# Storing each streamed weight block as 256 rows of 4 KB instead of 128 padded rows of 8 KB

**Trace summary.** One profiled execution on the slowest core, in us unless ns is written; L12 is line 12 of the kernel. 1 busy time (PEld: TensorE's weight loads), 2 busy tenths in 40 slices (PEclk: granted clock), 3 DMA queues, 4 the chain that ended last, 5 costly groups with the idle time before them and its releaser, 6 DMA issues.

```text
span 441.1 us, 7305 instructions; the slowest of 8 cores (439.2 to 441.1 us)
## 1 busy us (share of the span) xinstructions
PE 366.1 (83%) x2321; PEld 268.2 (61%) x2321; DVE 296.5 (67%) x413; ACT 243.1 (55%) x300; POOL 34.3 (8%) x90
## 2 busy tenths in 40 slices
PE   1384999987666999989999978957929999999992
PEld 0132679855435777768776355744617878878771
DVE  0426678775416887787886546756767789798854
ACT  1104572663306788787874235516335997888842
POOL 8630007300000000000000000000000000000000
PEclk9985999999956999999999758969986999999998
DMA  7999999999999999999999999999999999999981
GB/s 199 325 341 322 352 337 336 347 318 334 343 340 338 341 343 343 336 341 342 342 334 345 331 340 338 345 342 330 332 340 349 342 341 344 337 328 338 345 306 52
DMA packets 20847, 144.20 MB, mean 327 GB/s; under 512 B 2381, under 2 KB 2637, under 8 KB 3785
## 3 DMA queue, kind: packets, MB, share of 16 engines
q1 hardware_dynamic: 20442, 142.82, 95.7%
q0 software_dynamic: 224, 0.66, 0.4%
q10 hardware_dynamic: 144, 0.26, 0.2%
HBM read 142.54 MB, written 1.18 MB: 326 GB/s over the span
## 4 chain that ended last, share of the span: by engine, by line
DMA 84%; PE 6%; DVE 4%; issue 2%; SPq 2%; ACT 1%; DVEq 0%; ACTq 0%
DMA raw<-in_stream 84%; PE psum L611 4%; DVE w_lo L1033 2%; PE psum L626 1%; SPq L386 1%; ACT w_hi L814 1%; PE psum L534 0%; DVE h L1243 0%; SPq L392 0%; DVE xn L1178 0%; DVE ft_lo L1127 0%; PE psum L573 0%; ACT xn L1011 0%; ACT xn L1019 0%; DVE x L1143 0%
## 5 line engine op out<-in xcount | busy, mean ns | idle before, releaser
L1033 DVE TENSOR_TENSOR w_lo<-raw,w_hi 128x1024 fp32r<-128x1024 f32 x172 | 202.6, 1221 | 56.8 <-ACT w_hi L814 52.1
L814 ACT ACTIVATE w_hi<-raw 128x1024 fp32r<-128x1024 f32 x172 | 175.1, 1054 | 93.6 <-DMA raw<-in_stream 69.9
L611 PE MATMUL psum<-w_hi,h_hi 128*128 128x512 f32 x248 | 103.6, 418 | 28.4 <-DVE w_lo L1033 28.1
L611 PE MATMUL psum<-w_lo,h_hi 128*128 128x512 f32 x248 | 100.6, 405 | 0.0
L611 PE MATMUL psum<-w_hi,h_lo 128*128 128x512 f32 x248 | 100.3, 404 | 0.0
L534 PE MATMUL psum<-raw,cT 128*32 128x256 f32 x720 | 54.5, 443 | 28.8 <-DMA raw<-in_stream 28.8
L611 PEld LDWEIGHTS psum<-w_hi,h_hi 128*128 128x128 f32 x248 | 49.1, 198 | 47.8 <-issue 38.0
L534 PEld LDWEIGHTS psum<-raw,cT 128*32 128x32 f32 x720 | 23.7, 121 | 55.4 <-issue 47.1
L611 PEld LDWEIGHTS psum<-w_hi,h_lo 128*128 128x128 f32 x248 | 48.8, 197 | 11.0
L611 PEld LDWEIGHTS psum<-w_lo,h_hi 128*128 128x128 f32 x248 | 49.1, 198 | 9.7
L611 PE MATMUL psum<-w_hi,ft_hi 128*128 128x512 f32 x96 | 38.7, 403 | 3.5 <-DVE w_lo L1033 3.5
(11 more groups left out here) (137 smaller groups left out, 270.6 us busy)
## 6 DMA issues: line engine op xcount, KB each, us to landing
raw<-in_stream SPq DMA_DIRECT2D x133, 1024.0 KB, 9.3
raw<-in_stream SPq DMA_DIRECT2D x2, 512.0 KB, 8.8
x<-in_x SPq DMA_DIRECT2D x1, 512.0 KB, 8.9
ws_t<-in_ws_t SPq DMA_DIRECT2D x1, 512.0 KB, 26.7
w_pool<-in_w_pool SPq DMA_DIRECT2D x1, 256.0 KB, 23.1
out_y<-xn SPq DMA_DIRECT2D x1, 256.0 KB, 2.4
out_y<-xn ACTq DMA_DIRECT2D x1, 256.0 KB, 2.7
slot<-in_slot SPq DMA_DIRECT2D x1, 197.0 KB, 34.2
```

Source lines behind the costliest of these rows:

```text
L611: mm = nc.tensor.matmul(out[:, b, :], act[a][:, k0 + kk, :], w[c][:, piece * BANK:(piece + 1) * BANK], start=(first and kk == 0 and i == 0 ...
L814: sc.activation(w_hi[:, (2 * s + half) % HALVES, :], raw[:, n % RING, half * D:(half + 1) * D], ACT.Copy)\
L1033: dv.tensor_tensor(w_lo[:, buf, :], raw[:, n % RING, half * D:(half + 1) * D], w_hi[:, buf, :].bitcast(F32), ALU.subtract).then_inc(lo_rea ...
```

**Old kernel.**

| what | value |
|---|---|
| time, median of three runs | 442.92 us |
| span of the profiled execution, slowest core | 441.1 us (cores 439.2 to 441.1) |
| busy: TensorE / VectorE / ScalarE | 83% / 67% / 55% |
| bytes moved by the slowest core | 144.20 MB in 20,847 packets, mean 327 GB/s |
| share of the 16 transfer engines' span taken by SyncE's queue | 95.7% |
| time that VectorE and ScalarE take for one block's split | 1,221 ns and 1,054 ns |

**Task.**

```python
def trunk(x, c, ...):
    for l in range(DEPTH):                      # DEPTH = 2, D_MODEL = 1024, D_FF = 4096
        sh1, sc1, gt1, sh2, sc2, gt2 = adaln(c, w_ada[l], b_ada[l])
        h = rmsnorm(x, g_mix[l]) * (1 + sc1) + sh1
        if l % 2 == 0:
            out, ch, ph = even_mixer(h, ...)    # h @ w_in, 31-tap convolution and pooling, @ w_out
        else:
            out, vrows = odd_mixer(h, ...)      # h @ w_in, chunked spatial gating, @ w_out
        x = x + gt1 * out
        h = rmsnorm(x, g_ffn[l]) * (1 + sc2) + sh2
        f = jnp.square(jax.nn.relu(h @ w_ffn1[l])) @ w_ffn2[l]
        x = x + gt2 * f
    return rmsnorm(x, g_final), ...
```

**Modification.** The stream's array gets the shape (block, tile, partition, column) without unused floats. A block's transfer walks partition, tile, column in SBUF, and so reads two rows of 4 KB that lie 512 KB apart for each partition. What lands in SBUF, its place, the order of the blocks and everything computed are as before. Each of the last block's two transfers now reads 512 KB without gaps; before, each read 4 KB out of every 8,448 bytes.

```diff
 BLOCK = 2 * D
-PITCH = BLOCK + 64
...
             def stream(lo, hi):
                 for n in range(lo, hi):
                     slot_free(n)
-                    sp.dma_start(raw[:, n % RING, :], I["stream"][n, :, 0:BLOCK]).then_inc(raw_full[n % RING], 16)
+                    block_rows = I["stream"][n].rearrange("v p c -> p v c")
+                    sp.dma_start(raw[:, n % RING, :].rearrange("p (v c) -> p v c", v=2), block_rows).then_inc(raw_full[n % RING], 16)
...
             for half, landed in enumerate((raw_full[n % RING], late_second)):
                 cols = slice(half * D, (half + 1) * D)
-                sp.dma_start(raw[:, n % RING, cols], I["stream"][n, :, cols]).then_inc(landed, 16)
+                sp.dma_start(raw[:, n % RING, cols], I["stream"][n, half]).then_inc(landed, 16)
...
-    ins = {"stream": [len(ORDER), P, PITCH], "early": [P, E_ALL], "x": [P, D], "x_halo": [HALO, D], "slot": [P, C_ALL],
+    ins = {"stream": [len(ORDER), 2, P, D], "early": [P, E_ALL], "x": [P, D], "x_halo": [HALO, D], "slot": [P, C_ALL],
...
-    stream = np.zeros((len(ORDER), P, PITCH), f32)
+    stream = np.zeros((len(ORDER), 2, P, D), f32)
     for n, name in enumerate(ORDER):
-        stream[n, :, 0:BLOCK] = weight_block(w, name)
+        stream[n] = weight_block(w, name).reshape(P, 2, D).transpose(1, 0, 2)
```

**After the run.** Change in run time: +1.9%.

The changed kernel takes 451.07 us (median, 450.75 to 451.72) against 442.59 us of the kernel before beside it: a ratio of 1.0193, 95% interval 1.017 to 1.0216, or 8.5 us slower. The spans of the eight cores go from 439.2 to 441.1 us before to 446.7 to 449.1 us after, so every core loses, between 6.4 and 9.2 us.

A forecast was written before the change was run, and what follows sets the result against it. The prediction took the stream of weight blocks to bound the kernel. Its address term of +1 us, with all other terms zero, gave 443.9 us, range 437.5 to 453 us.

The forecast's parts named there:

- What bounds the kernel: Whole kernel: the stream of weight blocks bounds it, with transfer engines busy 0.99 to 1.00 between 205 and 400 us.
- The failed step: Stream's packets: 4 KB (168 ns) costs no more than half of 8 KB (385 ns), so about 17,000 more add zero.
- the engines wait for the memory: Stream's transfers: engines wait for memory that other cores read at the same time, so packet size is nearly free.
- The address term: Stream's reads in DRAM: all starts become multiples of 4 KB, losing 0.2% of some 420 us, or +1 us.
- The named rival: Stream's packets: fixed cost hidden by the thin tail, 10 ns per added packet, 11 us, giving 453 us; no separate chance.
- The issue: The queue's issuing of stream blocks: about 0.33 us a block against a pace of 3.1 us, stays hidden, zero.

**Why the direction and the range were right and the size was wrong.**

The main cause is the number of packets. A packet is a piece of a transfer that one of the core's 16 transfer engines moves; here it is one contiguous row in DRAM, and the change made two rows of 4 KB out of each row of 8 KB. Each packet holds its transfer engine for about 9 ns beyond the time of its bytes: the median packet took 309 ns for 8 KB, 159 ns for 4 KB and 84 ns for 2 KB, which is 75 ns for each 2 KB and 9 ns for the packet. The change made 17,023 packets more on a core, and 17,023 x 9 / 16 engines = 9.6 us. The kernel became slower by 8.5 us (451.07 against 442.59), and on another chip by 9.8 us. With 2 KB packets, 51,327 more, the same sum says 28.9 us and the kernel took 31.8 us more. The gaps between the rows are not the cause: 8 KB rows without the gap took the time of the kernel before (450.96 against 451.03 us), and the changed kernel with the gaps put back stayed at its own (ratio 1.0227 against 1.0218). The distance of 512 KB between a partition's two rows is not the cause either: with the two 4 KB rows side by side the kernel was slower still (ratio 1.0264 on the same chip), and these last 2 us have no known cause. Whether the 9 ns belong to the packet itself or to the start of each separate read in DRAM stays open, as in all these kernels one row is one packet.

The prediction was 443.9 us, slower the likeliest, between 437.5 and 453. A loss of 1 us was forecast and 8.5 us were measured. Point by point:

- **What bounds the kernel was read rightly.** The stream of weights sets the end, and its engines are busy for 0.99 to 1.00 of the time before and after. The loss appears at the stream's rate: the last projection block is split 7.7 us later, the first at the same time.
- **The failed step: the packet's size was called nearly free.** The prediction took the cost of smaller packets as zero. It computed 168 ns for a 4 KB packet from the thin tail of the kernel, where few packets wait, and set it against 385 ns for an 8 KB packet from the middle, a mean that holds 75 ns of waiting. Half of that mean is 192 ns, so the comparison could not have shown a fixed cost of 9 ns. Like with like, the medians, gives 159 against 309 / 2 = 154.5 ns. The medians were there to be read before the change: the last block of the kernel before goes in 256 packets of 4 KB, with a median of 159 ns on each of the eight cores. The term stood in the sum as zero and measured 8.5 us.
- **That the engines wait for the memory, and the packet's size is nearly free for that reason, was a wrong either-or.** They do seem to wait: the mean of an 8 KB packet is 75 ns above its median, but the wait didn't shrink when packets began to cost more: 75.2 ns before, 74.6 ns after. The fixed cost per packet was added to the wait instead of hiding in it. That fits engines busy for 1.00 of the time, which have no idle time that an added cost could fill.
- **The address term was there in the forecast and not on the chip.** The prediction gave +1 us to aligned, gapless starts; measured alone, on 8 KB packets, it is zero within 0.17%. So the forecast had the right sign by a term that is not there: that was luck.
- **The named rival came true.** It said: a fixed cost per packet that the tail hides, at 10 ns 11 us and a time of 453 us. The cost is 9 ns and the time 451.07 us. It was this rival alone, and not the sum, that stretched the range to the measured time, and its own sum, 442.9 + 10.6 = 453.5 us, lies just outside the range. The tail that the prediction leaned on held 256 packets of 4 KB, 128 more than 8 KB packets would have made; at 9 ns the added ones cost the core 128 x 9 / 16 = 0.07 us there, far below what a window of 2 us can show.
- **The issue stays hidden, as said, though not at 0.33 us a block.** SyncE's issue of nine blocks in the start grew from 6.28 to 18.83 us, and SyncE's share of the chain that ended last from 2% to 14%, yet the transfer behind them landed at 43.6 instead of 45.0 us and the first split of a weight block began at the same time. In a second profile of the changed kernel SyncE had 2% of the chain again, at the same loss.

The Trainium skill, in "DMA: Bandwidth & Descriptors", section "Why small descriptors are slow (HBM only)", gives each packet a fixed overhead of about 3 cycles on a bus inside the transfer engine. If that bus runs at the 850 MHz that the Trainium skill, in the same page's section "Where 436 GB/s comes from", gives for the fabric, this is 3.5 ns and, over 17,023 packets and 16 engines, an estimate of 3.8 us. The sign agrees with the runs; the size does not, since the traces show 9 ns, and the measurement decides. By that last section of the Trainium skill a port carries 32 bytes a cycle at 850 MHz, which is 27.2 GB/s. The rate of the bytes here is the same for an engine: 4,096 bytes more take 150 ns more, 27.3 GB/s.

**What to carry to other kernels.**

Where the transfer engines are busy for 1.00 of the time, count packets as well as bytes: here each one cost 9 ns of its engine, and added packets x 9 ns / 16 gives 9.6 us where 8.5 and 9.8 us were measured. The sum could have been made before any run, from the medians of the two sizes in the kernel before (159 ns for 4 KB, 309 ns for 8 KB). To judge a packet's own cost from a trace, compare the medians of its kinds under the same load, not a mean in one stage with a mean in another. The rearrangement in DRAM cut the contiguous piece per partition in half and so doubled the stream's packets, although it made the array gapless.

**What the runs showed of the hardware that was not expected.**

- The same kernel, the one before, took 442.59 us in the first comparison and 451.03 and 450.42 us on the two chips of the experiments. The changed kernel took 451.07 us in the first comparison and 460.25 us on another chip; its median packet was 159 ns in both and the mean, for 8 KB, 392.6 against 401.2 ns. So the difference lies in how long packets wait, not in how fast they move. That it is a property of the chips is likely and not shown, as each chip was used in one sitting. The changed kernel's 451.07 us is by chance the time of the kernel before on another chip, so kernels are compared here only by runs side by side on one chip.
- The gap of 256 bytes between rows did nothing, with 8 KB packets (ratio 1.0000, 0.9983 to 1.0017) or with 4 KB ones (1.0227 against 1.0218). The Trainium skill, in "DMA: Bandwidth & Descriptors", section "Latency and other measured facts", tells of large losses in copies between DRAM tensors at row pitches that are large powers of two, from 512 KiB up. The pitches from one partition's row to the next here, 8,192 and 4,096 bytes, show none, and a partition's two rows cost the same at 512 KB from each other as at 544 KB.
- With 4 KB packets, two pieces of a partition side by side with gaps were 0.45% slower than two tiles one behind the other (1.0264 against 1.0218 on one chip), with engines busy for 0.99 instead of 1.00. Its cause is open.
- Nine issues of 1 MB took SyncE 6.28 us in packets of 8 KB and 18.83 us in packets of 4 KB (26.18 us in packets of 2 KB), so it seems to be held up once enough packets wait. It cost nothing here, where SyncE only issues; on an engine that also computes it was not tried.
